# Prompt attention and gated recurrence issued as one section, with a bitwise threshold search instead of repeated eight-best passes

### What does this kernel compute?

```python
# A: sparse attention, 8 heads x 64; every query keeps its 256 best keys by an index score
sc = where(key_pos <= qpos, index_scores(q_idx, w_idx, k_idx), -inf)
_, idx = lax.top_k(sc, 256)
att = softmax(q . k[idx] / 8, masked where idx > qpos) @ v[idx]
# B: gated linear recurrence, 4 heads, key and value width 128
f = lb + (1 - lb) * sigmoid(bf); key = (1 - lb) * sigmoid(-bf); q = silu(bq)
S_t = diag(f_t) S_{t-1} + key_t i_t^T ;  o_t = S_t^T q_t
glr = rmsnorm(o) * silu(bg)
# then
x = x + concat(att, glr) @ w_out      # then FFN, per-layer input, layer 1, final norm
```

### What was edited?

The two stages become one, `attend_and_recur`. On every engine the 72 steps of the eight prompt tiles of the recurrence are dealt out among the 96 transposed parts of the attention's units, by a static share. To fit in the eight banks of PSUM, the attention uses two banks for scores, one for transposes and one for its output, where it had eight banks to itself; the recurrence uses four. The sample tile of the recurrence runs behind the attention, and its old state and the turned input (x_turned) are now loaded at that point, since they reuse the attention's memory.

The search of the best keys becomes a search of the threshold: sign and 31 bits of the 256th largest score are found one by one, each with one pass that compares and counts per tile, and then ties are resolved. Tiles 2 to 6 are searched together while the gates are projected. The last tile's sign and 23 bits are searched while the values are gathered, and its other 8 bits and the writing of its mask lie within the attention. The logarithms and cumulative sums (scans) of the gates move from the end of the gate projection to behind the sample rows' softmax.

```diff
+LAST_EARLY = 23
...
+    def logarithms(act):
+    def scans(dve):
+        dve.wait_ge(const_landed, 16)
+        for i in range(BH):
+            dve.wait_ge(log_taken, i + 1)
+            dve.wait_ge(*((stored_q[i % 2], 16 * BH // 2) if i < 2 else (stored_b[i % 2], 16 * (i // 2))))
+            dve.tensor_tensor_scan(out[:, i % 2, :], reset[:], f[:, i, :], 0.0, ALU.mult, ALU.add).then_inc(scanned, 1)
+    k.decay = (logarithms, scans)
...
+class RowSearch:
+    def __init__(self, k, ctx, name, tiles):
+        self.k, self.tiles = k, tiles
+        self.level, self.step, self.keep = (k.sb(ctx, f"{name}_{s}", [P, len(tiles)], I32) for s in ("level", "step", "keep"))
+        self.count = k.sb(ctx, f"{name}_count", [P, len(tiles)])
+        self.left = iter(range(30, -1, -1))
+    def spare(self, i):
+        at = mask_offset(i)
+        return self.k.iqT[:].rearrange("p d n -> p (d n)")[:, at:at + (i + 1) * P]
+    def count_from(self, dve, bound, op):
+        for n, i in enumerate(self.tiles):
+            dve.tensor_scalar(self.spare(i), mask_of(self.k, i), bound[:, n:n + 1], 0.0, op, ALU.add,
+                              accum_out=self.count[:, n:n + 1])
+        dve.drain()
+    def keep_step(self, dve):
+        self.count_from(dve, self.step[:].bitcast(F32), ALU.is_ge)
+        dve.tensor_scalar(self.keep[:], self.count[:], TOPK - 0.5, None, ALU.is_gt)
+        dve.drain()
+        dve.copy_predicated(self.level[:], self.keep[:], self.step[:])
+        dve.drain()
+    def sign(self, dve):
+        dve.memset(self.step[:], 0)
+        dve.memset(self.level[:], -1)
+        dve.drain()
+        self.keep_step(dve)
+    def bits(self, dve, n):
+        for _ in range(n):
+            b = next(self.left)
+            dve.tensor_tensor(self.step[:], self.level[:], self.k.bits[:, b:b + 1].broadcast_to([P, len(self.tiles)]), ALU.bitwise_xor)
+            self.keep_step(dve)
+    def room(self, dve):
+        self.count_from(dve, self.level[:].bitcast(F32), ALU.is_gt)
+        dve.tensor_scalar(self.count[:], self.count[:], -1.0, TOPK + 0.5, ALU.mult, ALU.add)
+        for n, i in enumerate(self.tiles):
+            dve.tensor_scalar(self.spare(i), mask_of(self.k, i), self.level[:, n:n + 1].bitcast(F32), None, ALU.is_equal)
+        dve.drain()
+    def rank(self, dve):
+        for n, i in enumerate(self.tiles):
+            w, k = (i + 1) * P, self.k
+            dve.tensor_tensor_scan(k.ikT[:, 0:w], k.ones[:, 0:1].broadcast_to([P, w]), self.spare(i), 0.0, ALU.mult, ALU.add)
+            dve.scalar_tensor_tensor(self.spare(i), k.ikT[:, 0:w], self.count[:, n:n + 1], self.spare(i), ALU.is_lt, ALU.mult)
+            dve.drain()
+    def write(self, dve):
+        k = self.k
+        for n, i in enumerate(self.tiles):
+            dve.scalar_tensor_tensor(mask_of(k, i), mask_of(k, i), self.level[:, n:n + 1].bitcast(F32), self.spare(i),
+                                     ALU.is_gt, ALU.add)
+        dve.drain()
+        for i in self.tiles:
+            dve.tensor_scalar(mask_of(k, i), mask_of(k, i), -1.0, -MASKED, ALU.add, ALU.mult)
+        dve.drain()
...
+PAIRS = H // 2
+UNITS = [(i, p) for i in range(NT) for p in range(PAIRS)]
+STEPS = [(c, i) for c in range(NT) for i in range(LEVELS + 2)]
+DIAG, CLOSE = LEVELS, LEVELS + 1
...
+def share_steps():
+    slots = [(u, n) for u in range(len(UNITS)) for n in range(len(parts(u)))]
+    work = [1.0 + len(quarters(u)[parts(u)[n][0]]) for u, n in slots]
+    share, done, at = {}, 0, 0.0
+    for slot, w in zip(slots, work):
+        at += w
+        upto = int(round(len(STEPS) * at / sum(work)))
+        share[slot] = range(done, upto)
+        done = upto
+    return share
+def attend_and_recur(k, ctx, block):
...
+    SCORE, TURN, OUT, PRODUCT, TURN_G, OUT_G = 0, 2, 3, 4, 6, 7
...
+        tile(0)
+        sp.dma_start(v, io["v_prompt"].rearrange("(i p) n -> p i n", p=P)).then_inc(v_landed, 16)
+        tile(1)
+        for c in range(2, tiles):
+            sp.wait_ge(out_turned, c - 1)
+            tile(c)
+        sp.wait_ge(attended, 1)
+        sp.dma_start(s0[:], io["state_glr"][0].rearrange("b h d v -> d (b h) v")).then_inc(s0_landed, 16)
+        sp.dma_start(k.xT[:], io["x_turned"].rearrange("(k p) n -> p k n", p=P)).then_inc(x_landed, 16)
+        sp.wait_ge(placed, use_count(NT))
+        sp.dma_start(io["glr_prompt"][0, 0].rearrange("h d v -> d h v"), state[:]).then_inc(state_stored, 16)
+        for h in range(BH):
+            sp.wait_ge(snew_made, h + 1)
+            sp.dma_start(io["glr_sample"][0].rearrange("b h d v -> h d b v")[h], snew[:, h % 2]).then_inc(state_stored, 16)
+            sp.wait_ge(state_stored, 16 * (h + 2))
+        sp.wait_ge(x_landed, 16)
...
+        def turn(u, n):
+            c, e = parts(u)[n]
+            t = turns_before(u) + n
+            pe.wait_ge(exped, 2 * u + e + 1)
+            if t:
+                pe.wait_ge(copied, t)
+            for x, j in enumerate(quarters(u)[c]):
+                m = pe.transpose(ps[:, TURN, x * P:(x + 1) * P], prob[:, u % 2, e, j * P:(j + 1) * P], k.ident[:])
+            m.then_inc(turned, 1)
...
+        def product(c, i):
+            n, s, last = rows_of(c), c % 2, len(levels_of(c))
+            u, e = use_count(c) + i, level_count(c) + i
+            if u >= 2:
+                pe.wait_ge(placed, u - 1)
+            if i < last:
+                pe.wait_ge(g_scaled, e + 1)
+            else:
+                pe.wait_ge(landed[s], 80 * (c // 2 + 1))
+            for h in range(BH):
+                lhs = uk[:, e % 2, h, 0:n] if i < last else key[:, s, h, 0:n]
+                rhs = uq[:, e % 2, h, 0:n] if i < last else q[:, s, h, 0:n]
+                m = pe.matmul(product_bank(u)[0:n, h * P:h * P + n], lhs, rhs, start=True, stop=True)
+            m.then_inc(multiplied, 1)
...
+        def step(s):
+            c, i = STEPS[s]
+            if i <= DIAG:
+                product(c, i)
+            else:
+                close(c)
+            if i == 2:
+                turn_keys(c)
+            if c and i == 6:
+                turn_out(c - 1)
...
+        for a in range(len(chunks(0))):
+            score(0, a)
+        for u, (i, p) in enumerate(UNITS):
+            ahead = u + 1 < len(UNITS)
+            if ahead:
+                score(u + 1, 0)
+            if i and p == 0:
+                turn_inverse(i - 1)
+            for n, (c, e) in enumerate(parts(u)):
+                turn(u, n)
+                if ahead and n == 0 and len(chunks(u + 1)) == 2:
+                    score(u + 1, 1)
+                for s in share[u, n]:
+                    step(s)
+                if e:
+                    weigh(u, c)
         turn_inverse(NT - 1)
+        sample_tile()
...
+        def step(s):
+            c, i = STEPS[s]
+            if s == 0:
+                dve.wait_ge(const, 64)
+            if c and i == 0:
+                update(c - 1)
+            if i < LEVELS:
+                scaled(c, i)
+            if i == 1:
+                edges(c)
+            if i:
+                place(c, i - 1)
+            if c and i == 3:
+                mean(c - 1)
+            if c and i == 4:
+                gate_out(c - 1)
+        def sample_tile():
+            c, n, s = NT, NS, NT % 2
+            update(c - 1)
...
+        for a in range(len(chunks(0))):
+            bias(0, a)
+        for u, (i, p) in enumerate(UNITS):
+            ahead = u + 1 < len(UNITS)
+            if ahead:
+                bias(u + 1, 0)
+            for n in range(len(parts(u))):
+                for s in share[u, n]:
+                    step(s)
+                if ahead and n == 0 and len(chunks(u + 1)) == 2:
+                    bias(u + 1, 1)
+                if n == 0 and i and p == 0:
+                    normalise(i - 1)
             if p == PAIRS - 1:
                 invert(i)
-            if i and p == 0:
-                normalise(i - 1)
-            if 1 <= i <= 4:
-                take_best(k, dve, best, (NT - 1,), 2 * (u - PAIRS), 2)
+            if i in (3, 4):
+                search.bits(dve, (31 - LAST_EARLY) // 8)
+            if i == 5 and p < 3:
+                (search.room, search.rank, search.write)[p](dve)
         normalise(NT - 1)
+        dve.drain()
+        dve.tensor_copy(inv[0:1, 0:1], k.ones[0:1, 0:1]).then_inc(attended, 1)
+        sample_tile()
...
+        def step(s):
+            c, i = STEPS[s]
+            if i < LEVELS:
+                level_exp(c, i)
+            if i == 1:
+                edge_exps(c)
+            if c and i == 2:
+                square(c - 1)
+            if i == 4:
+                copy_keys(c)
+            if c and i == CLOSE:
+                copy_out(c - 1)
...
         exp(0)
-        for u in range(len(steps)):
-            if u and steps[u][1] == 0:
-                copy_inverse(steps[u][0] - 1)
-            copy(u)
-            if u + 1 < len(steps):
+        step(0)
+        for u in range(len(UNITS)):
+            i, p = UNITS[u]
```

(255 more changed lines are left out.)

590 lines of the change are left out of this document (177 added, 413 removed).

### Where does the old version spend its time?

How to read it: one execution, slowest core, us unless ns; L and a number is a source line. 1 busy time by engine, 2 the same in 40 slices (tenths; PEclk the granted TensorE clock), 3 DMA queues, 4 the chain that set the end, 5 groups by cost and what they waited for, 6 DMA issues and landing times.

```text
span 3376.5 us, 43109 instructions
## 1 busy us (share of the span) xinstructions
PE 3056.3 (91%) x17854; PEld 2648.6 (78%) x17854; DVE 1755.1 (52%) x2159; ACT 757.0 (22%) x1121; POOL 833.1 (25%) x566
## 2 busy tenths in 40 slices
PE   8679996897768566699999999999999999999998
PEld 4664442675235455599999999999999999999998
DVE  3389988898786566423322233254343232223364
ACT  3311242233135322221111011132221101101141
POOL 4325232435500244012122122122012212112120
PEclk9889997998968877799999999999999999999999
DMA  2531110443600311211111111111111111111111
GB/s 90 148 116 42 61 59 16 146 117 123 178 1 1 132 47 39 75 51 45 43 51 38 50 50 38 50 51 55 47 38 50 39 49 50 38 50 50 38 51 58
DMA packets 151194, 209.02 MB, mean 62 GB/s; under 512 B 18631, under 2 KB 113095, under 8 KB 151005
## 3 DMA queue, kind: packets, MB, share of 16 engines
q1 hardware_dynamic: 135909, 155.90, 14.2%
q0 software_dynamic: 15104, 50.47, 5.1%
HBM read 183.79 MB, written 22.78 MB: 61 GB/s over the span
## 4 chain that ended last, share of the span: by engine, by line
PE 56%; DVE 2%; issue 0%; DVEq 0%; ACT 0%; DMA 0%; ACTq 0%
PE ps L1880 54%; PE ps L2276 1%; DVE square_total L1929 1%; PE ps L2327 1%; DVE x_split L1915 0%; PE ps L1938 0%; DVE y_rows L2709 0%; DVE xT L2593 0%; PE ps L1966 0%; DMA w_raw<-in_w_out 0%; DVEq L1930 0%; ACT exact L1923 0%; DVE w_split L2542 0%; DVEq L2643 0%; ACT w_split L2375 0%
## 5 line engine op out<-in xcount | busy, mean ns | idle before, releaser
L1880 PE MATMUL ps<-x_split,w_split 128*128 128x352 f32 x8064 | 1307.5, 323 | 10.8 <-DVE w_split L2542 10.7
L1880 PEld LDWEIGHTS ps<-x_split,w_split 128*128 128x128 f32 x8064 | 1299.6, 188 | 11.6 <-DVE w_split L2542 10.8
L2504 POOL TENSOR_TENSOR w_split<-w_raw,w_split 128x2048 fp32r<-128x2048 f32 x76 | 352.0, 4632 | 1485.5 <-ACT w_split L2375 1485.5
L1880 PE MATMUL ps<-hidden,w_split 128*128 128x352 f32 x3168 | 515.2, 323 | 4.3 <-DVE xT L2593 4.3
L1880 PEld LDWEIGHTS ps<-hidden,w_split 128*128 128x128 f32 x3168 | 512.0, 188 | 4.9 <-DVE xT L2593 4.9
L381 PE MATMUL ps<-w_chunk,hT 128*128 128x512 f32 (+2 forms) x912 | 362.1, 551 | 26.2 <-DMA w_chunk<-in_w_in 26.2
L2593 DVE TENSOR_TENSOR xT<-xT,ps 128x1056 f32<-128x1056 f32 x176 | 220.7, 1254 | 230.1 <-PE ps L1880 226.5
L2375 ACT CAST w_split<-w_raw 128x2048 fp32r<-128x2048 f32 x78 | 148.5, 1904 | 848.7 <-PE ps L1880 845.4
L381 PEld LDWEIGHTS ps<-w_chunk,hT 128*128 128x128 f32 (+1 forms) x912 | 160.4, 192 | 204.2 <-issue 173.8
L2570 DVE TENSOR_TENSOR silu<-ps,rstd 128x1056 f32<-128x1056 f32 x44 | 55.3, 1258 | 416.0 <-PE ps L1880 400.7
L2580 DVE TENSOR_TENSOR exact<-silu,ps 128x1056 f32<-128x1056 f32 x44 | 55.2, 1254 | 355.0 <-PE ps L1880 355.0
(11 more groups left out here) (320 smaller groups left out, 3288.9 us busy)
## 6 DMA issues: line engine op xcount, KB each, us to landing
w_raw<-in_w_up SPq DMA_DIRECT2D x44, 1024.0 KB, 5.1
w_raw<-in_w_down SPq DMA_DIRECT2D x22, 1024.0 KB, 5.0
w_chunk<-in_w_in SPq DMA_DIRECT2D x12, 1024.0 KB, 8.2
w_raw<-in_w_ple_gate SPq DMA_DIRECT2D x8, 1024.0 KB, 5.2
xT<-in_x_turned SPq DMA_DIRECT2D x1, 4224.0 KB
xT<-in_x_turned SPq DMA_DIRECT2D x8, 512.0 KB, 6.2
w_gate_tile<-in_w_in SPq DMA_DIRECT2D x8, 512.0 KB, 4.4
w_raw<-in_w_out SPq DMA_DIRECT2D x4, 1024.0 KB, 6.6
```

What stands on the lines that cost most here:

```text
L1880: m = pe.matmul(out, w[a], x[b][:, g * GC:(g + 1) * GC], start=first and i == 0, stop=last and i == 2)
L2504: pool.tensor_tensor(dst, raw[:, slot, 0:cols], high_part.bitcast(F32), ALU.subtract).then_inc(split_ready, 1)
```

### How long did it take before?

| | us |
|---|---|
| median of 3 runs | 3386.11 (3385.14 to 3390.53) |
| the profiled execution | 3378.39, span 3376.5 |
| busy in the span | PE 3056.3 (91%), DVE 1755.1 (52%), POOL 833.1 (25%), ACT 757.0 (22%) |
| DMA, mean over the span | 62 GB/s; the busiest of 40 slices 178 GB/s |

### What was predicted before the run?

No engine was taken to bound the two merged stages, which wait for each other. Interleaved part 325, sample tile 55 and start 10 make 390 us against 485 (minus 95); minus 15 ahead: 3386 - 110 = 3276 us, range 3220 to 3340.

### Did it help?

Change in run time: -1.6%.

| | before | after |
|---|---|---|
| median, us | 3385.62 (3383.88 to 3390.53) | 3331.45 (3328.72 to 3335.98) |
| profiled execution, us; its span | 3378.39; 3376.5 | 3328.72; 3326.9 |
| start of the attention in the span | 914.3 | 911.8 |
| attention and prompt recurrence | 208.4 + 220.5 | 376.2 |
| sample tile of the recurrence | 49.2 | 50.4 |

The change gained 54 us: the ratio is 0.9839, with a 95% interval of 0.9822 to 0.9856. The forecast was 3276 us, a gain of 110; the measured gain is just under half of that.

A forecast was written before the change was run, and what follows sets the result against it.

The forecast's parts named there:

- a gain of 95 us by filling one stage's waits with the other's work: Attention and recurrence merged: 390 us against 485, as attention's transposes and products fill PE's waits for scaled operands.
- the 78 us of eight-best passes in DVE's sum: Attention: last-tile passes taken off DVE's 147 and 185 us, some 20 added for remaining bits and mask, leaving 275.
- I estimate 325 us: Interleaved part of the merged section, without sample tile: 325 us, from about 255 us of PE and 235 of DVE.
- the allowance for imperfect overlap: Interleaved part: engines in fixed order, with one bank for transposes, will not overlap perfectly, hence 325 us against PE's 255.
- The two stages were put at 485 us: Before the change: attention about 200 us and recurrence about 285, the time against which the merged 390 us was set.
- The prediction's plain argument: Recurrence: no engine bounds it, PE busy 32.3 and DVE 33.3 of 50 us, so attention's work can fill the waits.
- 15 us ahead of the section: Before the attention: scans leave the path to the sample softmax, and last-tile passes are shorter than tile 6's search; minus 15.
- the strongest counter-case: Merged section: 96 slots each wait 4.6 us, 6.3 MB load exposed for 35 us; section 515, kernel 3415; slower 0.09.
- The clock: Merged section: denser work may be granted a higher clock, taking PE's work from some 323 us to perhaps 280.

### Why was the prediction right in direction and wrong in size?

The prediction was 3276 us, from a gain of 95 us by filling one stage's waits with the other's work and 15 us ahead of that. Measured were 3331.45 us, a gain of 54, at a ratio of 0.9839 (0.9822 to 0.9856).

- **The main cause of the gain is the search, not the merge.** With the search alone, and attention and recurrence still one behind the other, the kernel took 3336.06 us (ratio 0.9844, 0.9828 to 0.9861), as good as the whole change. The attention stage fell from 208.4 to 167.4 us, because DVE's work in it fell from 142 to 83 us: ACT's waits for the softmax's shift, which DVE makes, went from 62.9 to 2.5 us and PE's from 26.0 to 2.6. The prediction had the 78 us of eight-best passes in DVE's sum, but it read that sum only as a bound for the overlap and credited nothing to the attention by itself; what it booked as the merge's gain was in large part the search's.
- **The step that failed: "I estimate 325 us" for the interleaved part, with 10 us of start.** It took 376.2 us. The amounts of work were read well: PE 268 us (forecast 255), DVE 224 (235), the sample tile 50.4 (55). What was wrong was the allowance for imperfect overlap, 70 us above PE's work with no row behind it: PE stood idle for 108 us. The one bank for transposes, which the prediction named as a reason, cost PE 9.7 us of waits. In the listed order PE and DVE take turns: PE makes a unit's scores only when the unit before is done, DVE has waited for them (84.5 us in all), masks them first and scales the recurrence's operands behind that, and PE waits for the scaling (54.1 us). With the whole first step of a unit moved ahead of the mask on DVE, and nothing else changed, the part took 331.5 us and the kernel 3280.96 us (ratio 0.9693, 0.9676 to 0.9709). So about the 335 us that were forecast were in the change, and DVE's order cost 45 us; they split otherwise, though, 243 us of PE's work and 88 of idle time. With only the scaling moved the kernel took 3287.69 us.
- **The time that was to be filled was taken too long.** The two stages were put at 485 us, and the trace has 478.1: the attention begins at 914.3 us of the span. Their DVE work was put at 332 us (147 and 185), and the trace has 310. The first makes the forecast gain 7 us too large; the second did not decide it.
- **The merge as listed is worth little.** Merged, the two took 376.2 us; apart, both with the search, 389.0. With the merge and without the search the kernel took 3367.77 us, 18 less than before: 59 us more of DVE work lengthened the merged part by 33 us. The prediction's plain argument, that PE and DVE busy for some 65% of the recurrence leave room for the attention's work, holds only as far as each engine's list puts that work where the room is.
- **The second step that failed: 15 us ahead of the section.** The start moved by 2.5 us, and by 4 to 6 in the traces of the three other runs that keep the search. The scans did leave the path: the first product with gathered values came at 826.5 us, where it came at 835.3. But the stage's end did not follow. Before, DVE's search of a tile ended at 910.1 us and the last product with gathered values at 907.2; the prediction saw only the first of these two chains. After, DVE is done and waits 22 us, and the 64 gathers still span 85 us (819.2 to 903.8; 86 before).
- **The loads behind the attention** (state and turned input, 6.3 MB), which the strongest counter-case priced at 35 us, cost 1 us: the sample tile took 50.4 us where it took 49.2, while DMA moved 175 GB/s.
- **The clock** went the way that was assumed, but by less: PE's work in the interleaved part and the sample tile fell from 314 to 296 us, where 280 were forecast. In the interleaved part the granted clock was 0.83 of 2.4 GHz, with PE idle for 108 of 376 us; with the first step ahead PE idled 88 of 331 us, the clock was 0.90, and the same 1,852 matmuls took 243 us and not 268. So 25 of the 45 us come back as faster matmuls. The Trainium skill (TensorE: Matmul & The Clock Gate, Part 1) says that the ratio is set by how busy PE has been recently; the trace agrees within the merged section. From one stage to another the idle share alone does not order it: before the change PE idled 55 of 208 us in the attention at a clock of 0.77, and 88 of 220 us in the recurrence at 0.78.

The Trainium skill (Perfetto Trace Analysis, Optimization Strategy) says that for kernels with several regimes "performance may be improved by interleaving those regimes", and advises to find what ends the gaps on the limiting engine. Here the first sentence was worth 5 us in the medians as listed, 13 in the traces; the second, followed on PE's gap behind DVE's scaling, gave another 50.

What stays open: whether PE's remaining 88 us of idle time, 31 of them for a mask ahead of the next scores, could be filled as well, and what more banks for the scores would give. Neither was tried. How the search's gain splits between a shorter search and its new places was not run either; the rows allow an estimate of DVE's part. The search of the last tile took 81.5 us of DVE, all in the attention; after the change it takes 23 us there and 45 beside the gather of the values. By this estimate some 13 of the 58 us that left the attention come from the shorter search and 45 from the new place, which was free because tile 6 is now searched with tiles 2 to 5.

### What carries over to other kernels?

Before crediting an overlap, write both engines' lists side by side and follow one unit: work that is ready must stand ahead of work that waits for the partner, or the two engines take turns and the merge gains little. When a change has two halves, price each by itself in the stage where it acts; a shorter engine in a stage whose waits name that engine is a gain without any merge. A stage with two chains of nearly equal length gains only the difference when one is shortened.

### What did the runs show of the hardware?

A counting pass on DVE, a comparison with an accumulated sum, over 1,024 columns took 1279 ns, as long as one eight-best pass (1226) or its replacement (1209); the plain comparison of the same width in the changed kernel took 745.

```profile
L740 DVE TENSOR_SCALAR_CACHE_REDUCE iqT<-xT,last_search_step 128x1024 f32<-128x1024 f32 x8 | 10.2, 1279 | 1.1 <-issue 0.5
...
L770 DVE TENSOR_SCALAR iqT<-xT,last_search_level 128x1024 f32<-128x1024 f32 x1 | 0.7, 745 | 0.0
```

A bit thus needs one such pass where a round needed two, but it does not take half the time: on a single tile, bits follow each other every 2.14 us and rounds every 2.66, as the starts of the passes show (first the changed kernel beside the gather, then the kernel before in the attention). The small steps that compare the count and set the bit take up the rest.

```profile
862.30 1.28 DVE L740 TENSOR_SCALAR_CACHE_REDUCE iqT<-xT,last_search_step 128x1024 f32<-128x1024 f32 x1
...
864.44 1.28 DVE L740 TENSOR_SCALAR_CACHE_REDUCE iqT<-xT,last_search_step 128x1024 f32<-128x1024 f32 x1
```

```profile
955.88 1.22 DVE L1108 MAX8 best<-xT 128x8 f32<-128x1024 f32 x1
...
958.54 1.23 DVE L1108 MAX8 best<-xT 128x8 f32<-128x1024 f32 x1
```
